# Scaling the queries on GpSimd and summing both parts of an output in one PSUM bank, in a chunked delta rule

## The chip, the cores and the metric

One Trainium2 chip, one core. The metric is the device time of one execution of the whole kernel, in microseconds (us); a version's time is the median over its executions.

## What is computed

The kernel is one layer of a decoder step: modulation, one input projection, a dilated sliding-window attention (mixer A), a gated delta rule (mixer B), gates, output projections and a LayerNorm, for one prompt of 2048 tokens and 8 sampled sequences of 8 tokens. The change concerns the delta rule of the prompt alone, with 6 heads of 128 x 128. Cut to what matters:

```python
def step(S, xs):
    q_i, k_i, u_i, w_i, G_i, a_i = xs
    v_new = u_i - jnp.einsum('bhck,bhkv->bhcv', w_i, S)
    o = jnp.einsum('bhck,bhkv->bhcv', q_i * jnp.exp(G_i)[..., None], S) + jnp.einsum('bhij,bhjv->bhiv', a_i, v_new)
    g_last = G_i[..., -1]
    S = S * jnp.exp(g_last)[..., None, None] + jnp.einsum(
        'bhck,bhcv->bhkv', k_i * jnp.exp(g_last[..., None] - G_i)[..., None], v_new)
    return S, o
```

`G` is the running sum of a head's log decays within a block, `a_i` the masked products of queries and keys. An output `o` has two parts: the queries, scaled by `exp(G)`, times the state `S`, and `a_i` times the new values.

## The kernel before

The prompt's delta rule is `delta_prompt` (16 blocks of 128 tokens, taken as 8 pairs). Every engine has its own program, written out by hand; semaphores alone order them, and each engine runs its instructions in program order. All five programs run the same loop `for it in ITS` over -2 to 7, one pair of blocks a turn, and work on three pairs at once: in turn `it`, blocks c = 2 it and c + 1 go through the recurrence with the state `S`, blocks b = 2 (it + 1) and b + 1 have their triangular system closed, and blocks a = 2 (it + 2) and a + 1 get their Gram products and masks.

What happens to a block, and where:

- SyncE loads keys and queries (`xkq`, `load_kq`, L2265 and L2266), values (`xv`, L2272), the rows of `G` broadcast to all partitions (`G_in`, `load_gates`, L2278). Before it loads rows for a later pair it waits for GpSimd's addition `G_used`.
- GpSimd adds the causal limit to the rows of `G` (`gates`, L2362), ScalarE exponentiates them into `ET` (`decays`, L2730).
- TensorE makes the Gram products (`grams`, L2415), VectorE masks them into `UA` (`mask`, L2629): `UA[.., 0, ..]` is the system, `UA[.., 1, ..]` is `a_i`.
- The diagonal 32 x 32 pieces of both blocks' systems are stored to DRAM by SyncE and GpSimd (`store_system`, L2254) and read back in another layout into `sub_u` (`load_system`, L2248), half by each. VectorE eliminates them (`solve`, in pieces 0 to 7, with `eliminate`'s products L1000 and subtractions L1003). `solve(it + 2, 0..2)` stands at the end of a turn, pieces 3 to 7 at the start of the next.
- The solved pieces go out to `w_d` (SyncE, L2287) and come back into `TT` (`load_solution`, L2240, four DMAs on SyncE and four on GpSimd). VectorE transposes them (`turn_diag`, L2649), TensorE and ScalarE close the blocks (`couple32` L2466, `close32`, `couple64`, `close64`, with the copies `keep32`, `put32`, `fill_T`, `keep64`, `put64`).
- The recurrence: `keys_state` (TensorE, `S` times keys into the banks C[0] and C[1], L2508), `residual` (VectorE, `rv`, L2661), `solved` (L2526), `new_values` (ScalarE, `vn`, L2812), `outputs` (keys times `vn` into C[0] and C[1], L2533, and `UA` times `vn` into C[2] and C[3], L2538), `state` (VectorE, the new `S`, L2670), with `fade` on ScalarE (L2802).
- The output: `queries_state` (TensorE, L2517) multiplies unscaled queries with `S` into C[2] and C[3]; `queries` (ScalarE, L2792, six copies a block, one scale a head) takes that out as `qs`, scaled by `exp(G)`; `outputs` then overwrites the same banks, and `result` (VectorE, L2677, two sums a block) adds bank and `qs` into `o_d`. GpSimd stores `o_d` (`store`, L2356).

The rows of `G` come from the stage before (the attention of the samples): VectorE copies them into `G_row` (L1763), GpSimd stores them (L1550), ScalarE issues the first two broadcast loads (L1888). In the stage before that, the attention of the prompt, TensorE waits for queries and keys of a group at its scores and for its values one step later (`v_in`).

## Time and profile before

| | |
|---|---|
| median of 3 executions | 2409.03 us (2405.67 to 2409.82) |
| the profiled execution: its own time | 2410.2 us |
| span of its instructions | 2408.4 us |
| mean granted TensorE clock | 0.972 |
| TensorE busy, whole span | 2283.0 us (95%) |
| VectorE busy | 1634.6 us (68%) |
| ScalarE busy | 1160.9 us (48%) |
| GpSimd busy | 375.0 us (16%) |
| the turns of the prompt's delta rule | from about 1600 to 1866 us of the span |

How to read the profile: times are us from the first instruction of the span, durations of single instructions are ns where a row says mean. PE is TensorE's matmuls, PEld its weight loads, DVE VectorE, ACT ScalarE, POOL GpSimd, SP SyncE; a q behind a name is the engine's sequencer, where DMAs are issued. L2677 is line 2677 of the kernel. Names stand as output<-inputs, with the numbers of buffers left out. In a timeline, neighbours of one line are merged (x6), and brackets give how long the engine was idle before and who released it. A busy TensorE is not TensorE at its peak, since matmuls are pipelined and their ends are modelled. Landing is the time from the issue of a DMA until its last byte has arrived.

### The profile page before, as it was taken

To read this page: it belongs to the slowest core of one execution; us is meant where nothing else is said; L and a number is where in the kernel's file an instruction comes from. 1 tells how busy PE (TensorE), PEld (TensorE's weight loads), DVE (VectorE), ACT (ScalarE), POOL (GpSimd) and SP (SyncE) were. 2 spreads that over 40 slices of the span, in tenths; PEclk is the share of its full clock that TensorE was granted. 3 is DMA by queue.
4 is the path that set the end of the run, shared out by engine and by line. 5 is a ranking of instruction groups with operands and counts; after the bars stand their busy time and mean duration, and the time that the engine had idled before them with its cause. 6 is when DMAs were issued, how large, how long until landed. Compare 5 with 4: busy or idle time off the path is not lost. (4 is left out here: it accounts for less than half of the span.)

```text
span 2408.4 us, 45037 instructions
## 1 busy us (share of the span) xinstructions
PE 2283.0 (95%) x16842; PEld 2042.8 (85%) x16842; DVE 1634.6 (68%) x4012; ACT 1160.9 (48%) x2450; POOL 375.0 (16%) x628
## 2 busy tenths in 40 slices
PE   5999999999999999999999989679998899999998
PEld 2778788888899999999999977458888699999786
DVE  5877776554363776767544479558896877777797
ACT  4444444444431544444444478437776533333554
POOL 0000000000111111110000000223321034445100
PEclk8999999999999999999999999879999799999999
DMA  7232323332522223233233366975565656567563
GB/s 268 97 114 97 114 100 111 105 107 97 199 101 88 94 93 111 103 106 106 96 108 109 110 251 212 326 215 156 152 182 190 200 168 211 188 190 239 185 216 124
DMA packets 258249, 363.56 MB, mean 151 GB/s; under 512 B 56934, under 2 KB 192718, under 8 KB 253552
## 3 DMA queue, kind: packets, MB, share of 16 engines
q1 hardware_dynamic: 199456, 224.11, 30.2%
q0 software_dynamic: 36560, 125.17, 13.6%
q10 hardware_dynamic: 22016, 11.40, 1.7%
q8 instruction: 134, 2.20, 0.4%
q14 instruction: 83, 0.68, 0.1%
HBM read 246.94 MB, written 113.68 MB: 150 GB/s over the span
## 5 line engine op out<-in xcount | busy, mean ns | idle before, releaser
L315 PE MATMUL ps_f<-m_lo,w_hi 128*128 128x272 f32 (+1 forms) x2436 | 789.1, 324 | 12.2 <-DVE m_lo L633 5.5
L315 PE MATMUL ps_f<-m_hi,w_hi 128*128 128x272 f32 (+1 forms) x2436 | 794.2, 326 | 0.0
L315 PE MATMUL ps_f<-m_hi,w_lo 128*128 128x272 f32 (+1 forms) x2436 | 785.1, 322 | 0.0
L315 PEld LDWEIGHTS ps_f<-m_lo,w_hi 128*128 128x128 f32 x2436 | 459.2, 188 | 52.7 <-issue 16.4
L315 PEld LDWEIGHTS ps_f<-m_hi,w_lo 128*128 128x128 f32 x2436 | 460.1, 189 | 37.1
L315 PEld LDWEIGHTS ps_f<-m_hi,w_hi 128*128 128x128 f32 x2436 | 459.1, 188 | 33.8
L697 DVE TENSOR_TENSOR stage<-partial,ps_f 128x512 f32<-128x512 f32 (+2 forms) x348 | 183.5, 544 | 309.8 <-PE ps_f L315 299.2
L448 ACT ACTIVATE partial<-ps_f 128x272 f32<-128x272 f32 (+1 forms) x348 | 161.0, 463 | 381.4 <-PE ps_f L315 380.1
L410 ACT ACTIVATE w_hi<-w_raw 128x512 fp32r<-128x512 f32 x348 | 212.3, 625 | 195.8 <-PE ps_f L315 113.6
L604 DVE TENSOR_TENSOR w_lo<-w_raw,w_hi 128x512 fp32r<-128x512 f32 x348 | 239.2, 688 | 84.1 <-ACT w_hi L410 80.5
L723 DVE SCALAR_TENSOR_TENSOR conv<-stage,side,conv 128x1024 f32<-128x1024 f32 x108 | 138.3, 1280 | 8.1 <-ACT conv L464 6.8
L66 PE MATMUL ps_f<-wv_lo,m_hi 128*128 128x256 f32 (+1 forms) x384 | 108.9, 284 | 3.7 <-DVE wv_lo L767 3.7
L67 PE MATMUL ps_f<-wv_hi,m_lo 128*128 128x256 f32 (+1 forms) x384 | 109.2, 284 | 0.0
L68 PE MATMUL ps_f<-wv_hi,m_hi 128*128 128x256 f32 (+1 forms) x384 | 108.7, 283 | 0.0
L67 PE MATMUL ps_fm<-u_hi,w_tail_lo 128*128 128x256 f32 (+1 forms) x336 | 97.2, 289 | 0.0
L67 PE MATMUL ps_fm<-u_first_hi,w_tail_lo 128*128 128x256 f32 x336 | 95.0, 283 | 0.0
L1424 ACT ACTIVATE probs<-probs,stats 128x128 f32<-128x128 f32 (+1 forms) x192 | 85.8, 448 | 14.3 <-DVE stats L1397 14.3
L910 POOL DMA_DIRECT2D scratch_conv_d<-conv x36 | 19.5, 540 | 429.7 <-ACT conv L470 423.0
L470 ACT ACTIVATE conv<-conv 128x1024 f32<-128x1024 f32 (+1 forms) x36 | 39.1, 1087 | 80.8 <-DVE conv L723 52.0
L66 PEld LDWEIGHTS ps_f<-wv_lo,m_hi 128*128 128x128 f32 x384 | 72.9, 190 | 4.1 <-DVE wv_lo L767 4.1
L1000 DVE TENSOR_TENSOR sub_prod<-sub_u,sub_w 96x60 f32<-96x60 f32 (+34 forms) x434 | 70.7, 201 | 3.7 <-issue 3.2
L68 PEld LDWEIGHTS ps_f<-wv_hi,m_hi 128*128 128x128 f32 x384 | 73.2, 191 | 0.0
(773 smaller groups left out, 4702.9 us busy)
## 6 DMA issues: line engine op xcount, KB each, us to landing
w_raw<-in_w_feat SPq DMA_DIRECT2D x58, 1024.0 KB, 5.9
gates<-scratch_g_d SPq DMA_DIRECT2D x56, 256.0 KB, 3.3
m_rows<-scratch_parts_d SPq DMA_DIRECT2D x16, 768.0 KB, 4.8
z_f<-scratch_z_d ACTq DMA_DIRECT2D x13, 768.0 KB, 5.6
scratch_conv_d<-conv POOLq DMA_DIRECT2D x18, 544.0 KB, 3.0
scratch_conv_d<-conv POOLq DMA_DIRECT2D x18, 512.0 KB, 2.9
kc<-in_k_cache SPq DMA_DIRECT2D x8, 1152.0 KB, 15.6
vc<-in_v_cache POOLq DMA_DIRECT2D x8, 1152.0 KB, 17.7
```

What stands on the lines that cost most here:

```text
L66: pe.matmul(out, ah, bl, start=start, stop=False)
L67: pe.matmul(out, al, bh, start=False, stop=False)
L68: return pe.matmul(out, ah, bh, start=False, stop=stop)
L315: last = pe.matmul(out[:, 0:n], l[:, cols], r, start=start and k == 0 and nth == 0, stop=k == KH - 1 and nth == 2, skip_group_check=not start)
L410: act.activation(wh[j][:, :], source(q, j), ACT.Copy).then_inc(w_hi_done[j], 1)
L448: act.activation(f[:, which, 0:n], src[:, 0:n], ACT.Copy).then_inc(put, 1)
L470: act.activation(conv[:, j, 0:n], conv[:, j, 0:n], ACT.Silu).then_inc(conv_silu, 1)
L604: put(dve.tensor_tensor(wl[j][:, :], source(q, j), f32(wh[j][:, :]), ALU.subtract), w_lo_done[j])
L697: last = dve.tensor_tensor(by_residue(x[:, S_PRE:S_PRE + PT], stride_of(q), HT * h + at, m), left[:, 0:m], right[:, 0:m], ALU.add)
L723: put(dve.scalar_tensor_tensor(out=conv[:, j, 0:PT], in0=x[:, n:n + PT], scalar=w, in1=conv[:, j, 0:PT], op0=ALU.mult, op1=ALU.add), conv_ ...
L1000: dve.tensor_tensor(prod[:, rows, 0:m], u[:, i:i + 1, i + 1:].broadcast_to(some), w[:, rows, i:i + 1].broadcast_to(some), ALU.mult).then_i ...
L1424: act.activation(own, own, ACT.Exp, bias=stats[:, x.g, y.b, head:head + 1], accum_out=stats[:, x.g, y.b:y.b + 1, HPG + head]).then_inc(exp ...
```

## The change

Three things change. ScalarE exponentiates the rows of `G` in place once, and stores them as `eG_rows` in DRAM. In the loop, SyncE loads these rows broadcast to all partitions, half a block (3 heads, 128x384) at a time, into two buffers `eG`, and GpSimd multiplies the queries in `xkq` by them in place (`fade_queries`); TensorE's product of queries and `S` waits for that. TensorE no longer overwrites that product by the product with the new values: it adds to it in the bank, and ScalarE, in place of VectorE, copies the bank into `o_d` (`result`). `queries` and `qs` go. To free semaphores, the attention's later groups wait for their values on the semaphore of their queries and keys.

```diff
@@ attention, TensorE
-        v_in = [sem(f"v_in{g}") for g in range(NG)]
+        v_in = [sem("v_in0")] + qk_in[1:]
-                    pe.wait_ge(qk_in[x.g], (128, 80)[x.g - 1])
+                    pe.wait_ge(qk_in[x.g], (128 + 64, 80 + 16)[x.g - 1])
-                if x.g and x.k == 0:
-                    pe.wait_ge(v_in[x.g], (64, 16)[x.g - 1])
@@ stage before, ScalarE
             act.wait_ge(row_out, 16)
+            link(act.activation(G_row[:, :], G_row[:, :], ACT.Exp))
+            act.dma_start(t["eG_rows"].rearrange("b (h p) -> (b h) p", p=P), G_row[:, :]).then_inc(pair["eG_out"], 16)
@@ delta_prompt, SyncE
+            def load_query_decays(c):
+                for z in range(2):
+                    if c:
+                        sp.wait_ge(q_faded, 2 * c + z - 1)
+                    some = t["eG_rows"][c, 3 * P * z:3 * P * (z + 1)]
+                    sp.dma_start(eG[z][:, :, :].rearrange("p h n -> p (h n)"), some.partition_broadcast(P)).then_inc(eG_in, 16)
             for it in ITS:
+                if it == -2:
+                    sp.wait_ge(pair["eG_out"], 16)
+                    load_query_decays(0)
+                if it >= 0 and has(it + 1):
+                    load_query_decays(2 * (it + 1))
...
                 if later(it + 2) and it >= 0:
                     system(it + 2)
+                if has(it + 1):
+                    load_query_decays(2 * (it + 1) + 1)
@@ delta_prompt, GpSimd
+            def fade_queries(c):
+                pool.wait_ge(gram, 3 * c + 3)
+                pool.wait_ge(eG_in, 32 * (c + 1))
+                for z in range(2):
+                    q = xkq[c % 8][:, H3[z], 1, :]
+                    pool.tensor_tensor(q, q, eG[z][:, :, :], ALU.mult).then_inc(q_faded, 1)
...
                 if has(it + 1):
                     load_solution(pool, it + 1, 1)
+                    fade_queries(2 * (it + 1))
...
                 if has(it + 3) and it + 3 > 1:
                     gates(2 * (it + 3)), gates(2 * (it + 3) + 1)
+                if has(it + 1):
+                    fade_queries(2 * (it + 1) + 1)
                 if has(it) and has(it + 1):
                     store(2 * it + 1)
@@ delta_prompt, TensorE: queries_state and outputs
+                    pe.wait_ge(q_faded, 2 * c + z + 1)
...
-                        last = pe.matmul(C[2 + z][:, h % 3, :], x[:, h, 1, :], S[:, h, :], start=True, stop=True)
+                        last = pe.matmul(C[2 + z][:, h % 3, :], x[:, h, 1, :], S[:, h, :], start=h % 3 == 0, stop=False)
...
-                    pe.wait_ge(qs_put, 2 * c + z + 1)
...
-                        last = pe.matmul(C[2 + z][:, h % 3, :], UA[c % 6][:, h, 1, :], vn[:, h, :], start=True, stop=True)
+                        last = pe.matmul(C[2 + z][:, h % 3, :], UA[c % 6][:, h, 1, :], vn[:, h, :], start=False, stop=h % 3 == 2)
@@ delta_prompt, VectorE: result(c), result(c + 1) and this go
-                    dve.tensor_tensor(o[c % 2][:, H3[z], :], C[2 + z][:, 0:3, :], qs[:, H3[z], :], ALU.add).then_inc(o_put, 1)
@@ delta_prompt, ScalarE
-            def queries(c):
...
-                        last = act.activation(qs[:, h, :], C[2 + z][:, h % 3, :], ACT.Copy, scale=cf("eG", c, h))
-                    last.then_inc(qs_put, 1)
+            def result(c):
+                if c >= 2:
+                    act.wait_ge(o_out[c % 2], 16 * (c // 2))
+                for z in range(2):
+                    act.wait_ge(Av, 2 * c + z + 1)
+                    act.activation(o[c % 2][:, H3[z], :], C[2 + z][:, 0:3, :], ACT.Copy).then_inc(o_put, 1)
-                    fade(c), new_values(c), queries(c)
+                    fade(c), new_values(c)
...
                 if has(it + 1):
                     values(b)
+                if has(it):
+                    result(c)
...
-                if has(it):
-                    queries(c + 1)
...
                     keep32(b)
                     values(b + 1)
+                if has(it):
+                    result(c + 1)
```

How the order moves, first on GpSimd, in a turn of `delta_prompt` with blocks a in the first `UA` buffers. `TT<-scratch_w_d` is `load_solution`, `scratch_u_d<-UA_first` `store_system`, `sub_u<-scratch_u_d` `load_system`, `ET_first<-G_first` `gates`, `scratch_o_d<-o_d` `store`. Before:

```order
L2240 DMA TT<-scratch_w_d 16x12x32 x4
L2254 DMA scratch_u_d<-UA_first 32x6x32 x2
L2356 DMA scratch_o_d<-o_d 128x768
L2254 DMA scratch_u_d<-UA_first 32x6x32 x2
L2248 DMA sub_u<-scratch_u_d 48x1024
L2362 TENSOR_TENSOR ET_first<-G_first,causal_T 128x768 x2
L2356 DMA scratch_o_d<-o_d 128x768
```

And changed:

```order
L2241 DMA TT<-scratch_w_d 16x12x32 x4
L2383 TENSOR_TENSOR xkq<-xkq,eG_row 128x3x128 x2
L2255 DMA scratch_u_d<-UA_first 32x6x32 x2
L2371 DMA scratch_o_d<-o_d 128x768
L2255 DMA scratch_u_d<-UA_first 32x6x32 x2
L2249 DMA sub_u<-scratch_u_d 48x1024
L2377 TENSOR_TENSOR ET_first<-G_first,causal_T 128x768 x2
L2383 TENSOR_TENSOR xkq<-xkq,eG_row 128x3x128 x2
L2371 DMA scratch_o_d<-o_d 128x768
```

Two products for block b stand between `load_solution` and `store_system`, two for block b + 1 behind `gates`.

On SyncE, from the end of a turn into the next. `eG_row` are the two buffers of decay rows. Before:

```order
L2254 DMA scratch_u_d<-UA 32x6x32 x4
L2248 DMA sub_u<-scratch_u_d 48x1024
L2278 DMA G_first<-scratch_G_rows 128x768 x2
L2265 DMA xkq_first<-scratch_conv_d 128x6x128
L2266 DMA xkq_first<-scratch_conv_d 128x6x128
```

And changed:

```order
L2255 DMA scratch_u_d<-UA 32x6x32 x4
L2249 DMA sub_u<-scratch_u_d 48x1024
L2286 DMA eG_row<-scratch_eG_rows 128x384 x4
L2279 DMA G_first<-scratch_G_rows 128x768 x2
L2266 DMA xkq_first<-scratch_conv_d 128x6x128
L2267 DMA xkq_first<-scratch_conv_d 128x6x128
```

Four loads of decay rows stand between the read of the systems and the loads for later blocks: two for block b + 1 and, each behind a wait for GpSimd's product with the rows that the buffer held, two for the next turn's first block.

## Rows read from the trace of the kernel before

**Rows 1.** Windows, one turn: us; busy us (count) of PE, PEld, DVE, ACT, POOL; clock; DMA.

```profile
1678.46:1709.62 31.16, 29.31 (x338) 26.72 (x337) 28.34 (x152) 23.33 (x78) 8.00 (x13) 1.00 0.60 162
```

**Rows 2.** Timeline of DVE in one turn: start us, us, what, [idle <-releaser].

```profile
1680.02 0.18 DVE L1000 TENSOR_TENSOR sub_prod<-sub_u,sub_w 96x31 f32<-96x31 f32 x1
1696.10 0.27 DVE L1003 TENSOR_TENSOR sub_w<-sub_w,sub_prod 96x8 f32<-96x8 f32 x2
1696.40 1.89 DVE L2629 TENSOR_TENSOR UA<-ps_a,ET_first 128x512 f32<-128x512 f32 x3
1698.21 1.01 DVE L2677 TENSOR_TENSOR o_d<-ps_c,qs 128x384 f32<-128x384 f32 x2
1702.71 2.29 DVE L2649 STREAM_TRANSPOSE T<-TT 32x192 f32<-32x192 f32 x6
1707.38 1.16 DVE L2677 TENSOR_TENSOR o_d<-ps_c,qs 128x384 f32<-128x384 f32 x2 [0.18 <-PE ps_c L2538]
1709.62 1.64 DVE L2661 SCALAR_TENSOR_TENSOR rv<-ps_c,coef,bv 128x128 f32<-128x128 f32 x6 [1.08 <-PE ps_c L2508]
```

**Rows 3.** Timeline of SP's DMA issues at the end of the systems.

```profile
1696.39 0.33 SPq L2287 DMA_DIRECT2D scratch_w_d<-sub_w  x1
1698.51 2.51 SPq L2240 DMA_DIRECT2D TT<-scratch_w_d  x4
```

**Rows 4.** Landing of SP's fourth `TT` read (issued 1700.41), by its line L2240.

```profile
DMA to landing us min/median/max: 2.3/2.3/2.3
```

**Rows 5.** Waits of DVE, 1617 to 1866: total us, times, longest.

```profile
DVE T L2649 <- DMA TT<-scratch_w_d: 5.7, 5, 4.1
```

**Rows 6.** Timeline of PE in the same turn.

```profile
1692.96 3.69 PE L2415 MATMUL ps_a<-xkq_first 128*128 128x256 f32 x16 [0.71 <-ACT k_dec L2738]
1703.89 0.21 PE L2466 MATMUL ps_a<-T,UA_first 32*32 32x32 f32 x1 [0.34 <-DVE T L2649]
1708.65 1.60 PE L2508 MATMUL ps_c<-S,xkq 128*128 128x128 f32 x12
```

**Rows 7.** Timeline of POOL, the turn before.

```profile
1667.52 2.19 POOL L2240 DMA_DIRECT2D TT<-scratch_w_d  x4 [18.89 <-DMA scratch_w_d<-sub_w]
1671.40 1.14 POOL L2254 DMA_DIRECT2D scratch_u_d<-UA_first  x2
1675.05 0.53 POOL L2248 DMA_DIRECT2D sub_u<-scratch_u_d  x1 [2.51 <-DMA scratch_u_d<-UA_first]
1675.59 3.58 POOL L2362 TENSOR_TENSOR ET_first<-G_first,causal_T 128x768 f32<-128x768 f32 x2
```

**Rows 8.** Groups of lines, ACT, 1500 to 1920: busy us, mean ns, idle us.

```profile
L2792 ACT ACTIVATE qs<-ps_c,coef 128x128 f32<-128x128 f32 x96 | 26.5, 378 | 5.6 <-PE ps_c L2517 5.6
L2812 ACT ACTIVATE vn<-ps_c 128x384 f32<-128x384 f32 x32 | 15.4, 529 | 1.4 <-PE ps_c L2526 1.3
```

**Rows 9.** Landings of POOL's `sub_u` reads L2248 issued at 1675.05, 1769.69, 1802.57.

```profile
DMA to landing us min/median/max: 3.1/3.1/3.1
DMA to landing us min/median/max: 4.4/4.4/4.4
DMA to landing us min/median/max: 6.4/6.4/6.4
```

**Rows 10.** Timelines of POOL and DVE at the overlap near 1711.

```profile
1707.89 0.53 POOL L2248 DMA_DIRECT2D sub_u<-scratch_u_d  x1 [4.09 <-DMA scratch_u_d<-UA]
1708.43 3.59 POOL L2362 TENSOR_TENSOR ET_first<-G_first,causal_T 128x768 f32<-128x768 f32 x2
1711.19 0.90 DVE L1000 TENSOR_TENSOR sub_prod<-sub_u,sub_w 96x31 f32<-96x31 f32 x1
```

**Rows 11.** SP's last loads of a turn: timeline, landing of 1687.19, GB/s 1648 to 1679.

```profile
1686.71 1.26 SPq L2272 DMA_DIRECT2D xv_first<-scratch_conv_d  x2
DMA to landing us min/median/max: 6.2/6.2/6.2
GB/s 242 139 159 115 234 352 333 346 364 326 334 324 329 270 293 294 163 19 3 0 0 21 0 211 42 0 52 66 83 123 116 388 162 36 0 53 227 222 5 190
```

More of the change, by code:

```diff
@@ L965, in first_pair @@
                 norm_in=sem("g_norm_in"), u_out=[sem(f"u_out{s}") for s in range(2)], sub_in=[sem(f"sub_in{s}0") for s in range(2)], att_out=sem("att_out"),
-                G_loaded=[sem(f"G_loaded{j}") for j in range(2)], sub_ready=sem("sub_ready0"), G_used=sem("G_used"), gram=sem("gram"),
+                G_loaded=[sem(f"G_loaded{j}") for j in range(2)], sub_ready=sem("sub_ready0"), eG_out=sem("eG_out"), G_used=sem("G_used"), gram=sem("gram"),
                 masked=sem("UA_done"), sub_step=sem("sub_step"), E_done=sem("E_done"), causal_in=sem("causal_in"))
@@ L2196, in delta_prompt @@
         sub_prod = sb("sub_prod", [NSUB, SUB // 2, SUB])
-        S, S_dec, rv, vn, qs, o = sb("S", HW), sb("S_dec", HW), sb("rv", HW), sb("vn", HW), sb("qs", HW), many("o_d", 2, HW)
+        S, S_dec, rv, vn, o = sb("S", HW), sb("S_dec", HW), sb("rv", HW), sb("vn", HW), many("o_d", 2, HW)
+        eG = many("eG_row", 2, [P, NHB // 2, P])
         gate = sb("gate_strips", [P, 2, P])
@@ L2219, in delta_prompt @@
         E_done, kd_put, bv_put, TT32, TT64 = pair["E_done"], sem("kd_put"), sem("bv_put"), sem("TT32"), sem("TT64")
-        qs_put, vn_put = sem("qs_put"), sem("vn_put")
+        eG_in, q_faded, vn_put = sem("eG_in"), sem("q_faded"), sem("vn_put")
         late.update(o_out=o_out, o_last=o_last, s_out=s_out, gate_out=gate_out, G_used=G_used, sub_out=sub_out, YT64=YT64)
@@ L2670, in state @@
                     dve.tensor_tensor(S[:, H3[z], :], C[z][:, 0:3, :], S_dec[:, H3[z], :], ALU.add).then_inc(S_put, 1)
-            def result(c):
-                if c >= 2:
-                    dve.wait_ge(o_out[c % 2], 16 * (c // 2))
-                for z in range(2):
-                    dve.wait_ge(Av, 2 * c + z + 1)
-                    dve.tensor_tensor(o[c % 2][:, H3[z], :], C[2 + z][:, 0:3, :], qs[:, H3[z], :], ALU.add).then_inc(o_put, 1)
             for it in ITS:
@@ L2696, in _ @@
                     mask(a)
-                if has(it):
-                    result(c)
                 if later(it + 2):
@@ L2710, in _ @@
                     state(c + 1)
-                    result(c + 1)
                 if it == NP2 - 1:
@@ L2784, in put64 @@
                                ACT.Copy, scale=-1.0).then_inc(TT64, 1)
-            def queries(c):
+            def result(c):
+                if c >= 2:
+                    act.wait_ge(o_out[c % 2], 16 * (c // 2))
                 for z in range(2):
-                    act.wait_ge(qS, 2 * c + z + 1)
-                    if c:
-                        act.wait_ge(o_put, 2 * (c - 1) + z + 1)
-                    for h in range(3 * z, 3 * z + 3):
-                        last = act.activation(qs[:, h, :], C[2 + z][:, h % 3, :], ACT.Copy, scale=cf("eG", c, h))
-                    last.then_inc(qs_put, 1)
+                    act.wait_ge(Av, 2 * c + z + 1)
+                    act.activation(o[c % 2][:, H3[z], :], C[2 + z][:, 0:3, :], ACT.Copy).then_inc(o_put, 1)
             def fade(c):
@@ L2832, in _ @@
                     first_exponentials(act, tail, 1)
-                if has(it):
-                    queries(c + 1)
                 if has(it + 1):
@@ L2846, in _ @@
                     values(b + 1)
+                if has(it):
+                    result(c + 1)
+                if has(it + 1):
                     if not has(it + 2):
@@ L2856, in _ @@
                     if not has(it + 2):
-                        queries(b), new_values(b)
+                        new_values(b)
                     keep64(b + 1)
@@ L4175, in program @@
         merge_and_finish(nc, t, eps_o, tail, s_kept)
-_SCRATCH = dict(G_rows=(NBLK, NHB * P), norm_d=(2 * NHB, NT), u_d=(NBLK // 2, P // SUB, 2 * NHB, SUB, SUB), w_d=(NBLK // 2, NSUB, SUB // 2 * SUB),
+_SCRATCH = dict(G_rows=(NBLK, NHB * P), eG_rows=(NBLK, NHB * P), norm_d=(2 * NHB, NT), u_d=(NBLK // 2, P // SUB, 2 * NHB, SUB, SUB), w_d=(NBLK // 2, NSUB, SUB // 2 * SUB),
                 gate_d=(NC, D), conv_d=(T_CONV, P, NT), q_d=(T_Q, P, NT), z_d=(T_ZA + T_ZB, P, NT), g_d=(T_G, P, NT),
```

## The prediction

> **What bounds the kernel now.** The change lives in the prompt's delta rule, some 260 us of the 2408, so I read that stretch alone. It runs in turns of two blocks. A turn is the time from one residual `rv<-ps_c` of an even block (L2661) to the next, 31.16 us, in which TensorE is busy 29.31, VectorE 28.34, ScalarE 23.33 and GpSimd 8.00 [rows 1]. Two engines look full, so shares settle nothing; the waits must be followed.
>
> On VectorE, the small systems (L1000/L1003) start at 1680.02 right behind a residual and run to 1696.37. Then come a mask, the sum `o_d<-ps_c,qs` of 1.01 us that the change removes, another mask and residual, and at 1702.71 the transposes of `TT` [rows 2]. The solved system leaves through DRAM: SyncE stores `w_d` at 1696.39 and issues the four reads into `TT` from 1698.51 to 1701.02 [rows 3]. The last, issued at 1700.41, lands 2.3 us later, at 1702.7 [rows 4]: the transposes start the moment it lands. The table of waits has the same releaser, a DMA, for 5.7 us in this stretch, 4.1 of them in one late turn [rows 5]. Behind the transposes TensorE couples at 1703.89, and reaches `S` times keys at 1708.65 [rows 6], which releases the residual at 1709.62 [rows 2].
>
> So one loop closes: residual 1.6, systems 16.3, DRAM round trip 6.3, transposes to coupling 1.2, TensorE 4.8, and 1.0 to the next residual. These add up to 31.2, the turn. Whatever runs beside this loop is free, and whatever enters it is paid.
>
> **The change, part by part.**
>
> *VectorE loses* 32 sums, two pairs a turn. The first pair (1.01) runs while the `TT` reads are in flight: without it VectorE waits 1.0 longer for the same landing. The second pair (1.16, at 1707.38) stands before the residual, which waits 1.08 us for TensorE anyway [rows 2]. Both: 0 on the loop.
>
> *ScalarE loses* 96 scaled copies of 378 ns and gains 32 plain copies, priced at 529 ns by the equal 128x384 copies `vn`: 26.5 us busy for 15.4 [rows 8], 1.4 less a turn, on an engine with 8 us to spare. It brings `k_dec` forward, for which TensorE waits 0.71 at the Gram products [rows 6]. That point hangs on no term of the loop: TensorE is earlier there and then waits for VectorE's masks and residual. 0. Where ScalarE now waits for the attention product with work behind it, at the two ends of the stage, I bound the effect by one pair of copies, 1 us either way, and take 0.
>
> *TensorE* issues the same products; summing in the bank saves it no instruction. Its new wait, on the scaled queries, is satisfied some 6 us early in the first block of a turn: the scaling is done 2.0 after the issue of the `TT` reads, about when the transposes start, and the product follows `S` times keys, 5.9 behind that start [rows 2, 6]. In the second block it is more. 0. The merged semaphores of the attention join transfers that are all issued long before their group. 0. The exponential of 96 rows and its store on ScalarE, once: 0, under 1.
>
> *GpSimd gains* 32 products of 128x384, two pairs a turn. No row has that shape. Half of the 128x768 addition (3.58 for two, so 1.8 each) [rows 7] gives 0.9, and the full one bounds it at 1.8; I take 1.0, near half, plus some start-up. So 2.0 a pair, and both pairs are badly placed.
>
> First pair: between the `TT` reads and the stores of `u_d`. GpSimd's last stores were issued by 1672.54 and its read into `sub_u` at 1675.05 [rows 7]. Both move 2.0 later. That read landed after 3.1 us [rows 9], at 1678.15, 1.87 ahead of the systems' start at 1680.02. Now SyncE issues 384 KB of decay rows (two of 128x384) directly beside it, and where other loads followed at once such a read took 4.4 [rows 9]. Landing becomes 1675.05 + 2.0 + 4.4 = 1681.45, 1.4 late. Bounds: 0.1 (3.1 kept) to 1.4.
>
> Second pair: behind the additions of `ET`, which themselves start 2.0 later: GpSimd is then occupied from 1677.6 to 1681.2 by additions and to 1683.2 by products, while the systems want VectorE from 1680.02. In the turn where this overlap exists already, the additions run to 1712.02 and the first L1000, at 1711.19, takes 0.90 instead of 0.18 and ends at 1712.09 [rows 2, 10]. It paid 0.72 for 0.83 of overlap. So I charge the whole overlap: 1683.2 - 1680.02 = 3.2, less 0.2 for an operation slipped in between, 3.0 a turn. The late landing lies inside these 3.0. Bounds: 0 (one occurrence proves little) to 3.2.
>
> The page "SBUF — State Buffer", section "Who interferes with whom", of the Trainium skill makes a rule of it: a VectorE instruction with two SBUF inputs contends with a GpSimd instruction that reads SBUF, and the loser blocks for the whole instruction. By that rule the overlap is charged in every turn, as in my sum; by the one row taken as chance, the sum would be the first rival's. The trace agrees with the rule at its one occurrence, 0.72.
>
> Turns: six systems start behind such additions. In the turn at 1707.89 GpSimd waited 4.09 for its stores [rows 10], so the burst ends at 1709.9 + 0.5 + 3.6 + 2.0 = 1716.0, 4.8 after 1711.19; less the 0.72 already paid and 0.2, 3.9. The sum is 5 x 3.0 + 3.9 = 18.9. The seventh has no additions, and its `sub_u` read, 6.4 us in flight beside big loads [rows 9], is relieved because those loads now wait for the scaling; a gain of up to 1.5 against 1.8 of overlap: 0.
>
> Sum: **+19 us**. The profiled execution took 2410.2, so 2429; against the median of 2409.0, **2428.0**.
>
> **Rivals.**
>
> *Landing only.* The overlap with GpSimd costs nothing and just `sub_u` is late: 6 x 1.4 = 8, so 2417. For it: one row of 0.90 in the whole stage. Against it: that operation ends 0.07 after GpSimd's.
>
> *Faster: VectorE is what is short.* If the transposes waited for VectorE's work and not for the landing, removing the first pair would give 1.0 in each of seven turns: -7, so 2402. It decides from the point where the last `TT` read lands before 1701.7, with GpSimd's products outside the systems. For it: 28.34 of 31.16 busy. Against it: landing at 1702.7 and start at 1702.71. "Perfetto Trace Analysis", section "Optimizing Scalar/DVE Operations", of the Trainium skill says that with VectorE saturated, moving work to ScalarE or even GpSimd may make sense, and warns of their common port in the same place; by its first half, both pairs would be worth 2.2 a turn, 17 in all, 2392.
>
> *No change.* The products fit the gaps, `sub_u` lands in time, nothing gained: 2409. Against it: a margin of 1.87 for 2.0 of new work.
>
> *Loads late as well.* SyncE's next decay rows wait for the second pair, and the loads of rows, keys, queries and values behind them. The last one, issued at 1687.19, landed after 6.2, at 1693.4 [rows 11]. It moves by 4.0 and, with 384 KB more at the 330 GB/s of such loads, by another 1.2, to 1698.6; the `w_d` store moves to 1699.4. 0.8 is left. In turns with less, the store queues behind the loads; at up to 1.5 in four turns, +6 on top: 2434.
>
> That the change does not do what it says: the sums could move from VectorE to a ScalarE that then blocks on the product with its queue behind it; 1 us at the ends is what I find room for.
>
> **How the numbers follow.** Forecast 0.50 (2420 to 2432), late loads too 0.12 (to 2438), landing only 0.18, no change 0.13, faster 0.07. The predicted time is the forecast's, 2428.0. The range has to leave out at most 2 in 10: from 2411, which cuts off the faster case and most of no change, to 2438. 0.2%, about what a measurement of this kernel can tell from no change, is 4.8 us. Faster 0.07, same 0.13, slower 0.80.
>
> **What would show each step.** Right: turns of about 34 us; L1000 operations of 1 us where GpSimd's products run; VectorE's wait for `TT` up by about 1 a turn; `o_d` copies of about 0.53 on ScalarE; GpSimd's products near 1.0, its last `u_d` store 2.0 later against the landing of `TT`; TensorE's busy time unchanged and its idle time up by 3 a turn. Wrong: no long L1000 (then landing only), a product far from 1.0, or transposes that start without waiting for the landing.

## The result, and the profile after

The changed kernel takes **2431.6 us** (median of 4 executions, 2429.5 to 2437.5) against 2409.4 (4, 2405.7 to 2410.4) of the kernel before, measured beside it: a ratio of 1.0090, 95% interval 1.0076 to 1.0105, or 18 to 25 us more. The profiled execution's span is 2427.7 us, 19.3 more than the 2408.4 of before; TensorE's mean granted clock is 0.971 (0.972).

Windows of two neighbouring turns, from residual to residual, to be held against [rows 1]: us, then busy us (count) of PE, PEld, DVE, ACT and POOL, the granted clock, the DMA share and GB/s.

```profile
1718.50:1752.43 33.93, 30.43 (x338) 27.69 (x337) 27.82 (x148) 21.92 (x70) 12.03 (x16) 0.95 0.64 169
1686.11:1718.50 32.39, 28.91 (x338) 26.57 (x337) 27.50 (x149) 21.93 (x70) 11.69 (x17) 1.00 0.59 170
```

These two turns are 2.8 and 1.2 us longer than 31.16, though VectorE and ScalarE have less to do in them (28.34 and 23.33 before). GpSimd has more: 12 in place of 8. TensorE makes the same 338 matmuls, in the first of them at a granted clock of 0.95.

VectorE's timeline through one such turn, start, duration and idle time with its releaser, beside [rows 2]:

```profile
1686.11 1.64 DVE L2685 SCALAR_TENSOR_TENSOR rv<-ps_c,coef,bv 128x128 f32<-128x128 f32 x6 [2.42 <-PE ps_c L2532]
1687.67 0.73 DVE L1000 TENSOR_TENSOR sub_prod<-sub_u,sub_w 96x31 f32<-96x31 f32 x1
1688.43 0.92 DVE L1003 TENSOR_TENSOR sub_w<-sub_w,sub_prod 96x31 f32<-96x31 f32 x1
1689.39 0.19 DVE L1000 TENSOR_TENSOR sub_prod<-sub_u,sub_w 96x30 f32<-96x30 f32 x1
...
1705.23 3.68 DVE L2653 TENSOR_TENSOR UA<-ps_a,ET_first 128x512 f32<-128x512 f32 x6
1708.83 1.63 DVE L2685 SCALAR_TENSOR_TENSOR rv<-ps_c,coef,bv 128x128 f32<-128x128 f32 x6
1711.58 2.29 DVE L2673 STREAM_TRANSPOSE T<-TT 32x192 f32<-32x192 f32 x6 [1.12 <-DMA TT<-scratch_w_d]
1714.85 1.23 DVE L2694 TENSOR_TENSOR S<-ps_c,S_dec 128x384 f32<-128x384 f32 x2 [0.97 <-PE ps_c L2558]
1718.50 1.64 DVE L2685 SCALAR_TENSOR_TENSOR rv<-ps_c,coef,bv 128x128 f32<-128x128 f32 x6 [2.42 <-PE ps_c L2532]
1721.19 0.19 DVE L1000 TENSOR_TENSOR sub_prod<-sub_u,sub_w 96x31 f32<-96x31 f32 x1 [1.05 <-issue]
```

The removed sums have turned into waiting: 1.12 for the landing of `TT`, where the first pair stood, and 2.42 instead of 1.08 for `S` times keys, where the second stood. From transposes to residual it is 6.92 us, as before. The new costs are elsewhere. The first two operations of the systems take 0.73 and 0.92 us instead of 0.18 and 0.19, and the next systems begin 1.05 late. The profile names no releaser for that (`issue`); GpSimd's read into `sub_u`, issued at 1716.95, landed 4.2 us later, at 1721.1, just before they begin.

GpSimd's timeline of the same stretch, beside [rows 7]:

```profile
1675.90 1.96 POOL L2383 TENSOR_TENSOR xkq<-xkq,eG_row 128x384 f32<-128x384 f32 x2
...
1682.68 0.53 POOL L2249 DMA_DIRECT2D sub_u<-scratch_u_d  x1 [2.03 <-issue]
1683.22 3.59 POOL L2377 TENSOR_TENSOR ET_first<-G_first,causal_T 128x768 f32<-128x768 f32 x2
1687.36 1.95 POOL L2383 TENSOR_TENSOR xkq<-xkq,eG_row 128x384 f32<-128x384 f32 x2 [0.55 <-DMA eG_row<-scratch_eG_rows]
```

The two long VectorE operations (1687.67 to 1688.40, 1688.43 to 1689.36) lie on GpSimd's second pair (1687.36 to 1689.31): each ends within 0.1 us of the end of one product.

SyncE's issues in the first turn show a third cost:

```profile
1613.12 8.72 SPq L2286 DMA_DIRECT2D eG_row<-scratch_eG_rows  x4
1621.88 0.90 SPq L2279 DMA_DIRECT2D G_first<-scratch_G_rows  x2
...
1630.99 1.47 SPq L2273 DMA_DIRECT2D xv_first<-scratch_conv_d  x2
1632.50 1.39 SPq L2295 DMA_DIRECT2D scratch_w_d<-sub_w  x1
```

The third and fourth loads of decay rows wait for GpSimd's second pair, and hold everything behind them until 1621.88. The values are issued at 1630.99, the store of `w_d` right behind them, and by its line it takes up to 5.5 us to land:

```profile
DMA to landing us min/median/max: 2.0/2.1/5.5
```

And a fourth, in the windows of the turn at 1671 (columns as above):

```profile
1668.00:1671.00 3.00, 1.28 (x12) 1.08 (x10) 3.00 (x29) 3.00 (x12) 0.00 (x0) 1.00 1.06 269
1671.00:1674.00 3.00, 1.88 (x5) 1.52 (x6) 2.83 (x8) 0.20 (x1) 0.30 (x1) 0.57 0.33 93
1674.00:1678.00 4.00, 4.00 (x16) 3.64 (x15) 2.75 (x8) 0.00 (x0) 3.99 (x7) 0.50 0.34 62
```

```profile
1672.12 3.78 PE L2439 MATMUL ps_a<-xkq 128*128 128x256 f32 x8 [2.85 <-DVE UA_first L2653]
1675.70 2.71 PE L2542 MATMUL ps_c<-S,xkq_first 128*128 128x128 f32 x12
1675.94 0.69 DVE L2653 TENSOR_TENSOR UA_first<-ps_a,ET_first 128x512 f32<-128x512 f32 x1 [1.02 <-PE ps_a L2439]
```

TensorE sat idle for 2.85 us until the systems were done and VectorE could mask. In that window the granted clock is 0.57 and in the next 0.50, the lower of the two levels (1.2 GHz). Eight Gram products take 3.78 us, twelve products with queries 2.71; at full clock in the turn of [rows 6] sixteen Gram products took 3.69, and twelve products of that size 1.60. VectorE's last mask waited 1.02 us for those Gram products, the residual stands behind it, and `S` times keys came 1.1 late.

To see where the 19.3 us lie, I split every turn of both traces at the same events (start and end of the systems, landing of `w_d`, transposes, residual; each read from the timelines and landings) and added up the differences over the seven turns, in us:

| stretch of the loop | after minus before | largest in one turn |
|---|---|---|
| systems (start of the first L1000 to end of the last L1000) | +9.1 | 16.69 to 18.94 |
| end of the last L1000 to landing of `w_d` | +5.5 | 2.49 to 5.89 |
| landing of `w_d` to transposes | +0.6 | |
| transposes to residual | +5.9 | 6.92 to 8.55 |
| residual to next systems (landing of `sub_u`) | +1.9 | |
| ahead of the first turn | -3.8 | |
| behind the last residual | +0.1 | |

The last L1003 ends 0.2 us behind the last L1000, so systems of 16.1 us here are the 16.3 of the prediction. The +1.9 is a net figure: in three turns the next systems begin 1.1 to 2.8 later, in one 3.3 earlier.

Each column is one execution, and the ends vary from one to another: over the profiled executions of the experiments the -3.8 runs from -5.3 to +1.4, the +0.1 from -0.6 to +5.7. The medians differ by 22 and the two traces by 19 because the profiled execution was the longest of four before and the shortest of four after.

### The profile page after: what moved, and what is told of

It is laid out like the page before. It is cut to its first block and busy times, and to the rows that moved or that the text cites. A ratio compares the mean times of both kernels' runs of the same rounds, so it can differ in the third digit from the quotient of the medians.

```text
span 2427.7 us, 45023 instructions
## 1 busy us (share of the span) xinstructions
PE 2287.0 (94%) x16842; PEld 2049.7 (84%) x16842; DVE 1627.9 (67%) x3980; ACT 1150.0 (47%) x2387; POOL 405.6 (17%) x660
## 5 line engine op out<-in xcount | busy, mean ns | idle before, releaser
L1000 DVE TENSOR_TENSOR sub_prod<-sub_u,sub_w 96x60 f32<-96x60 f32 (+34 forms) x434 | 75.7, 212 | 5.4 <-issue 4.9
L1003 DVE TENSOR_TENSOR sub_w<-sub_w,sub_prod 96x60 f32<-96x60 f32 (+34 forms) x434 | 75.1, 211 | 0.5
## 6 DMA issues: line engine op xcount, KB each, us to landing
vc<-in_v_cache POOLq DMA_DIRECT2D x8, 1152.0 KB, 16.1
```

The lines of the kernel that those rows point to most:

```text
L1000: dve.tensor_tensor(prod[:, rows, 0:m], u[:, i:i + 1, i + 1:].broadcast_to(some), w[:, rows, i:i + 1].broadcast_to(some), ALU.mult).then_i ...
L1003: dve.tensor_tensor(w[:, rows, i + 1:], w[:, rows, i + 1:], prod[:, rows, 0:m], ALU.subtract).then_inc(step, 1)
```

## The experiments

Each was timed in 5 rounds beside the kernel before. Ratios are to that kernel. A time in us is the run's own median; a difference to the kernel before is the ratio less 1, times 2409. "Over the turns" means the sum over the seven turns of the profiled execution against before, as in the table; one execution can lie some us off its run's median (7 in run 4). Diffs are against the changed kernel.

**1. The sum in the bank alone.** The loads of decay rows, GpSimd's products and TensorE's wait for them are gone; the queries enter unscaled.

```diff
-                    load_query_decays(0)
-                if it >= 0 and has(it + 1):
-                    load_query_decays(2 * (it + 1))
...
-                if has(it + 1):
-                    load_query_decays(2 * (it + 1) + 1)
...
-                    fade_queries(2 * (it + 1))
...
-                if has(it + 1):
-                    fade_queries(2 * (it + 1) + 1)
...
-                    pe.wait_ge(q_faded, 2 * c + z + 1)
```

> The changed kernel without the scaling of the queries: no loads of decay rows, no products on GpSimd, no wait for them on TensorE (the queries enter unscaled); what stays is the sum in the bank, the plain copies on ScalarE and VectorE's 32 sums less. Theory (those sums stood beside the landing of TT and a wait for TensorE, and the 6 us that the run with products of one column still cost were the loads of decay rows, by their order on SyncE): 2406 to 2412, the transposes again 0.02 after the landing of TT. Rival (VectorE was short of time): 2404 or less. Rival (the 6 us were the copy on ScalarE, or idle stretches of TensorE that ScalarE's shorter work opens): 2414 or more.

Measured: 2412.0 us, ratio **0.9996** (0.9981 to 1.0010), no change. VectorE's timeline in one of its turns:

```profile
1694.54 3.68 DVE L2644 TENSOR_TENSOR UA<-ps_a,ET_first 128x512 f32<-128x512 f32 x6
1698.14 1.63 DVE L2676 SCALAR_TENSOR_TENSOR rv<-ps_c,coef,bv 128x128 f32<-128x128 f32 x6
1700.88 2.29 DVE L2664 STREAM_TRANSPOSE T<-TT 32x192 f32<-32x192 f32 x6 [1.12 <-DMA TT<-scratch_w_d]
1704.15 1.23 DVE L2685 TENSOR_TENSOR S<-ps_c,S_dec 128x384 f32<-128x384 f32 x2 [0.97 <-PE ps_c L2549]
1707.80 1.64 DVE L2676 SCALAR_TENSOR_TENSOR rv<-ps_c,coef,bv 128x128 f32<-128x128 f32 x6 [2.42 <-PE ps_c L2524]
1709.36 0.20 DVE L1000 TENSOR_TENSOR sub_prod<-sub_u,sub_w 96x31 f32<-96x31 f32 x1
```

The systems before these began at 1678.16, so the turn is 31.20 us against 31.16: 2.2 us of work less a turn on VectorE, and all of it is waiting now. The rival of a short VectorE is out.

One wait of TensorE has grown as well. Ahead of the coupling it was idle for 0.34 us in [rows 6]; here it is idle for 1.2 to 1.8, since VectorE's masks and residual come earlier and the landing of `TT` does not. In one turn a lower clock stood behind that wait (timeline, then a window, columns as above):

```profile
1733.43 0.21 PE L2482 MATMUL ps_a<-T,UA 32*32 32x32 f32 x1 [1.47 <-DVE T L2664]
1734.00:1737.00 3.00, 3.00 (x16) 3.00 (x16) 0.89 (x3) 2.28 (x8) 1.37 (x2) 0.52 0.41 97
```

From transposes to residual that turn took 8.55 us in place of 6.92, with no product and no load of decay rows in the kernel. In the last turn the landing of `w_d` was 1.6 later as well. The medians show no cost, but such lateness in a single turn does not by itself point to GpSimd or the loads.

**2. Products of one column.** The loads come back, with all waits; GpSimd's products shrink to 128x3, so only one column of each head is scaled.

```diff
-                    q = xkq[c % 8][:, H3[z], 1, :]
-                    pool.tensor_tensor(q, q, eG[z][:, :, :], ALU.mult).then_inc(q_faded, 1)
+                    q = xkq[c % 8][:, H3[z], 1, 0:1]
+                    pool.tensor_tensor(q, q, eG[z][:, :, 0:1], ALU.mult).then_inc(q_faded, 1)
```

> GpSimd's products take one column of each head (128x3) in place of 128x384; waits, loads of decay rows and everything else stay; the queries are scaled in that column alone. Theory (the added time is what GpSimd's 64 us of products do to VectorE's systems, to the stores of u_d and, through longer idle stretches, to TensorE's clock): 2409 to 2413, no L1000 or L1003 above 0.5 us in the stage, no idle stretch of TensorE above 1.5 us ahead of the Gram products, granted clock 1.0 there. Rival (the decay rows' 6 MB of loads cost by themselves, delaying the stores of w_d, 5.5 us by the trace of after): 2415 to 2418. Rival (copying the bank on ScalarE holds something up): 2420 or more.

Measured: 2416.9 us, ratio **1.0023** (1.0014 to 1.0033), 5.5 us. My theory gave 0 to 4 and the rival of the loads 5 to 8: the rival is right for this part. Systems are at 16.1 to 16.4 everywhere; the landing of `w_d` is again late, 6.1 us over the turns, and transposes to residual 4.8. So the loads, with their waits, cost even beside products of next to nothing (0.20 us each). Run 1, without both, cost nothing.

**3 and 4. One pair at a time.** `n` is the number of columns multiplied; the first of the two has `n = 1 if c % 2 else P`, the second `n = 1 if c % 2 == 0 else P`.

```diff
-                    q = xkq[c % 8][:, H3[z], 1, :]
-                    pool.tensor_tensor(q, q, eG[z][:, :, :], ALU.mult).then_inc(q_faded, 1)
+                    n = 1 if c % 2 else P
+                    q = xkq[c % 8][:, H3[z], 1, 0:n]
+                    pool.tensor_tensor(q, q, eG[z][:, :, 0:n], ALU.mult).then_inc(q_faded, 1)
```

> The products of the first block of a turn (ahead of the stores of u_d) stay whole, those of the second (behind the additions) shrink to one column. Theory (the second pair costs most: in the trace of after each turn's systems take 1.2 to 2.2 us longer, 9.1 in sum, and TensorE's lower clock behind them 5.9 more): 2415 to 2419, systems of 16.1 to 16.8. Rival (it is the lateness of the u_d stores and of the read of sub_u, so the first pair): 2427 or more.

> The other half: the first pair shrinks to one column, the second stays whole. The additions and the second pair then start 2.0 us earlier against the systems. Theory: the overlap with the systems is less but not gone, since the pair still ends some 2 us behind the systems' start: about one blocked product and two VectorE operations of about 0.9 a turn, 2420 to 2427. Rival (the first pair is what costs): 2413 or less.

Measured: first pair only **1.0062** (1.0046 to 1.0077), 15 us; second pair only **1.0047** (1.0030 to 1.0064), 11 us. Over the 5.5 of the loads, the first pair is worth 9 and the second 6; with both, 5.5 + 9 + 6 = 21, near the 22 of the whole. I had put the weight the other way round: run 3's median, 2426.5, is above its theory and just under its rival's 2427, while run 4's, 2422.7, is in its theory's range. The traces tell them apart. With the first pair only, systems take 16.0 to 16.1 in the six turns after the first (17.6 there, beside the additions), and in six turns they start only when `sub_u` lands, up to 1.9 us behind the residual. With the second pair only, just one turn starts late, by 0.4, and systems take 17.4 to 17.6 in four turns. The intervals of the two runs overlap, so their order is not shown, but neither is small.

**5. Memsets in the place of the second pair.**

```diff
-                    q = xkq[c % 8][:, H3[z], 1, :]
-                    pool.tensor_tensor(q, q, eG[z][:, :, :], ALU.mult).then_inc(q_faded, 1)
+                    n = 1 if c % 2 else P
+                    q = xkq[c % 8][:, H3[z], 1, 0:n]
+                    last = pool.tensor_tensor(q, q, eG[z][:, :, 0:n], ALU.mult)
+                    if c % 2:
+                        last.then_inc(tiny_done, 1)
+                        pool.wait_ge(tiny_done, 2 * (c // 2) + z + 1)
+                        for k in range(6):
+                            last = pool.memset(eG[z][:, k // 2, 64 * (k % 2):64 * (k % 2) + 64], 0.0)
+                    last.then_inc(q_faded, 1)
```

> As e2, but GpSimd fills the time of each product of the second pair with six memsets of 128x64 that read nothing, behind the product of one column. Theory (a VectorE instruction with two SBUF inputs is held for the length of a GpSimd instruction that reads SBUF): as e2 within 3 us, systems of 16.1 to 16.8, no VectorE operation of 0.9. Rival (any work of GpSimd at this place, by its occupation or its writes, slows VectorE and delays what stands behind it): 2428 or more, L1000 or L1003 longer beside the memsets.

Measured: **1.0068** (1.0054 to 1.0082), 1.2 us of the median above run 3, so within the 3 us, though both lie above the 2415 to 2419 that I expected. GpSimd and VectorE where they overlap:

```profile
1725.66 0.20 POOL L2385 TENSOR_TENSOR xkq<-xkq,eG_row 128x3 f32<-128x3 f32 x1 [0.79 <-DMA eG_row<-scratch_eG_rows]
1725.92 0.58 POOL L2390 MEMSET eG_row<- 128x64 f32 x6
1726.46 0.20 POOL L2385 TENSOR_TENSOR xkq<-xkq,eG_row 128x3 f32<-128x3 f32 x1
1726.72 0.58 POOL L2390 MEMSET eG_row<- 128x64 f32 x6
```

```profile
1725.82 0.18 DVE L1003 TENSOR_TENSOR sub_w<-sub_w,sub_prod 96x30 f32<-96x30 f32 x1
1726.04 0.29 DVE L1000 TENSOR_TENSOR sub_prod<-sub_u,sub_w 96x29 f32<-96x29 f32 x2
1726.26 0.28 DVE L1003 TENSOR_TENSOR sub_w<-sub_w,sub_prod 96x29 f32<-96x29 f32 x2
```

Right under the memsets the eliminations keep their pace (two merged operations in 0.28, 0.18 each). Under the full products of the changed kernel 13 eliminations, one to a product, took 0.73 to 1.03 us. That GpSimd is busy is therefore not enough. But a memset here takes 0.15 us and a product 1.00, so this run alone does not tell reading from length. The trace of the kernel before does, ahead of the first turn, where one long memset lies over eliminations with two inputs in SBUF:

```profile
1589.39 1.38 POOL L2364 MEMSET TT<- 128x1536 f32 x1 [7.10 <-PE ps_so L1616]
1589.67 0.36 DVE L1000 TENSOR_TENSOR sub_prod_s<-sub_u,sub_w 96x68 f32<-96x68 f32 x2
1589.95 0.35 DVE L1003 TENSOR_TENSOR sub_w<-sub_w,sub_prod_s 96x68 f32<-96x68 f32 x2
```

The memset lasts 1.38 us, and the pairs under it take 0.36 and 0.35; the same shapes take 0.36 (from 1623.84) and 0.36 (from 1624.12) in the turns. No elimination under it is held. What holds VectorE is a GpSimd operation that reads SBUF, until that operation ends. By "SBUF — State Buffer", "Who interferes with whom", of the Trainium skill, a VectorE instruction with two SBUF inputs contends with a GpSimd instruction that reads SBUF, but "not with one that only writes it"; both halves agree with the traces, 0.9 us against 0.18.

**6. The decay rows behind the loads.** On SyncE the load for the next turn's first block, which waits for the second pair, moves behind the loads of rows, keys, queries and values.

```diff
                 if it == -2:
                     ...
                     load_query_decays(0)
-                if it >= 0 and has(it + 1):
-                    load_query_decays(2 * (it + 1))
...
                 if later(it + 2) and it + 2 > 1:
                     load_v(it + 2)
+                if it >= 0 and has(it + 1):
+                    load_query_decays(2 * (it + 1))
```

> The changed kernel, but SyncE issues the decay rows of the next turn's first block, which wait for GpSimd's second pair, behind the loads of rows, keys, queries and values, and not ahead of them. Theory (this wait pushes those loads late, so that the store of w_d lands after 3.7 to 5.5 us instead of 2.1 in two turns, with a lower clock behind it): 2425 to 2428, w_d landed at most 2.6 behind the systems in the turns of the stage. Rival (the loads' volume and not their order is what delays the store): 2430 to 2434, and the first pair itself waits for its rows.

Measured: 2427.6, **1.0073** (1.0059 to 1.0087), 4 us below the changed kernel, though the two intervals overlap. The landing of the `w_d` store by its line, now:

```profile
DMA to landing us min/median/max: 2.0/2.1/2.6
```

It is the order and not the volume that made the store late: over the turns its share falls from +5.5 to +0.3, and transposes to residual from +5.9 to +1.7. Of these 9 us the median shows at most some 4, since the systems then wait more for `sub_u` (+4.7 in place of +1.9) and take longer themselves (+10.5 in place of +9.1).

**7. The first pair behind the stores.** GpSimd stores `u_d` first and scales in its wait for their landing, ahead of the read of `sub_u`.

```diff
                     load_solution(pool, it + 1, 1)
-                    fade_queries(2 * (it + 1))
...
                     store_system(pool, 2 * (it + 2) + 1, 1)
+                if has(it + 1):
+                    fade_queries(2 * (it + 1))
+                if later(it + 2):
                     load_system(pool, it + 2, 1)
```

> The changed kernel, but GpSimd's first pair stands behind the stores of u_d, in its wait of 2.5 to 4 us for their landing, in front of the read of sub_u. Theory (what the first pair costs is the delay of those stores, 10 us by the run without the first pair's opposite): the read goes out at its time of before, 2422 to 2427; the second pair still overlaps the systems. Rival (the first pair costs by other ways, as the decay rows that come later): 2430 or more.

Measured: 2424.2, **1.0056** (1.0043 to 1.0068), 8 us below the changed kernel. Over the turns the wait for `sub_u` goes from 1.9 us above before to 2.4 below, and the systems from +9.1 to +5.6. The landing of `w_d` (+3.7 in place of +5.5) and transposes to residual (+2.1 in place of +5.9) fell too, so the trace does not put the whole gain on the stores of `u_d`.

**8. The queries ahead.** TensorE's product of queries and `S` for the second block, which now needs no bank from VectorE, fills the idle stretch.

```diff
+                if has(it) and it < NP2 - 2:
+                    queries_state(c + 1)
                 if later(it + 2) and it >= 0:
                     grams(a + 1, (1, 2))
                 if it == NP2 - 2:
                     gates()
-                if has(it):
+                if has(it) and it >= NP2 - 2:
                     queries_state(c + 1)
```

> The changed kernel, but TensorE's product of the second block's queries and S goes ahead of the last two parts of the Gram products, which wait for VectorE's first mask: 1.5 us of work moves into the idle stretch of 1.5 to 4.6 us there. Theory (idle stretches of TensorE at that place are followed by a granted clock of 0.5 to 0.8, which makes S times keys late by 0.7 to 1.6 us in the turn): three or four turns give back about 1 each, 2426 to 2429. Rival (the late S times keys has another cause, or the clock falls all the same): 2431 to 2433.

Measured: 2435.2, **1.0109** (1.0093 to 1.0124): not faster, and above both ranges. In several turns the idle stretch was only moved, to the wait for `TT`; transposes to residual is +6.8 over the turns in place of +5.9, late by 3.0 in one turn, 1.6 in another and 2.2 in the last.

**9. A filler.** The same product is done twice, the first time as a filler ahead of the Gram products; `again` leaves out its signal, and the second overwrites it.

```diff
+                if has(it) and it < NP2 - 2:
+                    queries_state(c + 1, again=True)
                 if later(it + 2) and it >= 0:
                     grams(a + 1, (1, 2))
```

> The changed kernel, with TensorE's product of the second block's queries and S done once more than needed: 1.5 us of extra matmuls in the idle stretch ahead of the last two parts of the Gram products, its result being overwritten by the same product at its own place. Theory (idle stretches of 2.8 to 4.6 us there are followed by a granted clock of 0.5 to 0.8, which makes S times keys late): the transposes-to-residual time is 6.9 in the turns whose only idle stretch was this one, 2427 to 2431 in spite of the added work. Rival (the clock has nothing to do with it): 2431 to 2434, the residuals as late as in the changed kernel.

Measured: 2436.7, **1.0103** (1.0085 to 1.0121): a miss on the time. On the clock the trace agrees with the theory. Windows and TensorE's timeline at the place shown above:

```profile
1676.00:1679.00 3.00, 1.81 (x10) 1.47 (x9) 2.96 (x13) 1.01 (x4) 0.00 (x0) 1.00 0.26 73
1679.00:1683.00 4.00, 4.00 (x33) 3.78 (x31) 3.09 (x9) 1.38 (x6) 3.81 (x6) 1.00 0.30 55
```

```profile
1674.91 1.50 PE L2542 MATMUL ps_c<-S,xkq_first 128*128 128x128 f32 x12
1677.60 1.99 PE L2439 MATMUL ps_a<-xkq 128*128 128x256 f32 x8 [1.19 <-DVE UA_first L2656]
1679.43 1.50 PE L2542 MATMUL ps_c<-S,xkq_first 128*128 128x128 f32 x12
```

With 1.19 idle instead of 2.85 the clock stays at 1.00, and the same products take 1.99 and 1.50 in place of 3.78 and 2.71. In the second to fifth of the seven turns transposes to residual is 6.92. The length of the idle stretch does not decide it alone, though. In the sixth turn of the same execution TensorE was again idle for 2.85 behind the filler, and the clock stayed at 1.00:

```profile
1814.94 1.99 PE L2439 MATMUL ps_a<-xkq 128*128 128x256 f32 x8 [2.85 <-DVE UA L2656]
1815.00:1818.00 3.00, 3.00 (x20) 2.79 (x21) 3.00 (x6) 0.00 (x0) 0.00 (x0) 1.00 0.43 106
```

Transposes to residual gave back 1.7 us over the turns, but systems, `w_d` and `sub_u` took back more than that in the profiled execution, and the medians show no gain. What the lower clock is worth in time is therefore not shown by itself.

**10. The three moves together** (6, 7 and 8).

> The three moves together. If the causes are separate: 2412 to 2419, what is left being the second pair's overlap with the systems, 1.3 us a turn. If they hide one another (a wait shortened in one place shows in the next): 2420 or more. Faster than 2409 would need the plain copy or TensorE's order to give something, which nothing so far shows.

Measured: 2414.2, **1.0021** (1.0013 to 1.0029), 5 us above before. What stays are the systems, +7.4 over the turns, with one held operation for each product, and the landing of `TT`, +1.9; the other stretches are at or below their times of before. VectorE's start of the systems in one turn:

```profile
1678.44 0.91 DVE L1000 TENSOR_TENSOR sub_prod<-sub_u,sub_w 96x31 f32<-96x31 f32 x1
1679.39 0.92 DVE L1003 TENSOR_TENSOR sub_w<-sub_w,sub_prod 96x31 f32<-96x31 f32 x1
```

**11. All products outside the systems.** The first pair runs while `w_d` is being stored, the second in the wait for the stores of `u_d`; SyncE's rows for the second block go around the reads into `TT`, and those for the first block of the next turn behind the loads, as in run 6.

```diff
@@ SyncE, solution(p)
                 sp.dma_start(t["w_d"][p], sub_w[p % 2][:, :, :].rearrange("p c r -> p (c r)")).then_inc(sub_out, 16)
+                load_query_decays(2 * p + 1, (0,))
                 load_solution(sp, p, 0)
+                load_query_decays(2 * p + 1, (1,))
@@ SyncE, the loop
-                if it >= 0 and has(it + 1):
-                    load_query_decays(2 * (it + 1))
...
                     load_v(it + 2)
+                if it >= 0 and has(it + 1):
+                    load_query_decays(2 * (it + 1))
...
-                if has(it + 1):
-                    load_query_decays(2 * (it + 1) + 1)
@@ GpSimd
+                    pool.wait_ge(sub_step, SUB_STEPS * (it + 2))
+                    fade_queries(2 * (it + 1))
                     load_solution(pool, it + 1, 1)
-                    fade_queries(2 * (it + 1))
...
                     store_system(pool, 2 * (it + 2) + 1, 1)
+                if has(it + 1):
+                    fade_queries(2 * (it + 1) + 1)
+                if later(it + 2):
                     load_system(pool, it + 2, 1)
...
-                if has(it + 1):
-                    fade_queries(2 * (it + 1) + 1)
```

> The changed kernel with all of GpSimd's products out of the time in which VectorE eliminates: the first pair behind a wait for the end of the systems, during the 2.1 us in which w_d is stored, in front of the reads into TT; the second behind the stores of u_d, in the wait for them; SyncE issues one half of its decay rows between the store of w_d and the reads into TT, the other behind those, and the rows of the first block behind the loads, as in the run that moved them. Theory: systems back at 16.0 to 16.2, no VectorE operation of 0.9, u_d and sub_u at their times of before: the time of before within 4 us, 2406 to 2413, and 2 to 8 below the run with three moves. Rival (the products' delay of the TT reads, or 192 KB of rows beside the round trip of w_d, puts on the critical loop what it takes off the systems): 2414 or more, with landings of w_d or TT later by 0.5 us or more a turn. Rival that the earlier end of ScalarE's and VectorE's parts now shows: below 2405.

Measured: ratio **1.0009** (0.9998 to 1.0021), so 0 to 5 us: no difference from before that can be told. By the ratios it is 3 us below run 10, by the medians 0.4, and the intervals overlap, so the two are not told apart. The median, 2413.8, lies 0.8 above the range that I expected; the systems are back at 16.0 to 16.1 in four turns, and the landing of `TT` is 1.4 later over the turns. GpSimd in one turn:

```profile
1698.73 1.96 POOL L2383 TENSOR_TENSOR xkq<-xkq,eG_row 128x384 f32<-128x384 f32 x2 [15.83 <-DVE sub_w L1003]
1701.02 2.22 POOL L2241 DMA_DIRECT2D TT<-scratch_w_d  x4 [0.34 <-DMA scratch_w_d<-sub_w]
...
1706.96 1.95 POOL L2383 TENSOR_TENSOR xkq<-xkq,eG_row 128x384 f32<-128x384 f32 x2 [0.88 <-DMA eG_row<-scratch_eG_rows]
1710.18 0.55 POOL L2249 DMA_DIRECT2D sub_u<-scratch_u_d  x1 [1.27 <-DMA scratch_u_d<-UA]
```

The first pair ends 0.34 before GpSimd could have read anyway. Two turns measure 31.07 and 31.10 us, the turn of before. No elimination is held by a product; three are by the additions, as one was before.

**12. The same with the queries ahead**, by the edit of run 8.

> The same, and the second block's product of queries and S ahead of the last two parts of the Gram products. If TensorE's idle stretch in front of these is what lowers its clock in the run without it, this is 1 to 4 us faster than that run; if no idle stretch over 1.5 us is left there, or the clock is 1.0 there anyway, the same within 1.5 us.

Measured: ratio **1.0007** (0.9991 to 1.0022), the same as run 11. Whether TensorE's order matters there stays open within 3 us.

## Why the prediction was right, point by point

The sign, the size and the place were right: 2428.0 forecast, 2431.6 measured, inside 2411 to 2438. That the sum came out so near is in part luck: it charged 18.9 us to the systems, which took 9.1 more, and left out the 13.9 us of the next four rows of the table.

- **VectorE's sums are free: right.** Run 1 shows it for the time, 0.9996. The second pair's gap was 1.08 and is now 2.42, the first's 1.12 new. The second rival, 2402, fell with it. "Perfetto Trace Analysis", "Optimizing Scalar/DVE Operations", of the Trainium skill says that with VectorE saturated it may make sense to move work off it. The trace does not agree that it was: 28.34 busy of 31.16 [rows 1] did not make it the bound, and 2.2 us a turn less on it gave nothing. Not foreseen was that TensorE then runs ahead and idles longer before the coupling, with a lower clock behind it in one turn of run 1.
- **ScalarE and the plain copies: right**, 532 ns measured for 529 from [rows 8]. That `k_dec` comes forward costs nothing, as run 1 shows.
- **GpSimd's product: right**, 1.00 us.
- **A held VectorE operation for each product: right in kind, too large in size.** The term was 3.0 a turn, 3.9 in the slow one; measured, systems grow by 1.2 to 1.5 in four turns, 2.3 in the first, 0.7 in the slow one and 0.7 in the last, where I had 0; 9.1 in sum instead of 18.9. The step that failed is the 3.2 us of overlap. I moved the burst by 2.0 and left the start of the systems where it was. But that start moves too, by the late residual or the late `sub_u`: in the turn shown, additions end at 1686.82, before the systems' 1687.67, and only the pair of products, to 1689.31, lies on them.
- **The late landing of `sub_u` lies inside the 3.0: wrong.** It delays the systems' start and then the products hold them as well. Run 3 against run 2 puts 9 us on the first pair, which the sum had at nothing of its own. The late starts are of the size forecast (1.1 in two turns, 2.8 in a third, for 1.4). The seventh systems, forecast at 0, began 3.3 earlier and took 0.7 longer.
- **Late loads: given as a rival at 0.12, they happened**, with the mechanism as written (the decay rows' wait for the second pair pushes the loads, and the store lands late behind the values): 5.5 us over the turns where the rival had 6, 3.4 of them in one turn. In run 6 they are down to 0.3. They belong to the forecast, not beside it.
- **"TensorE is earlier there and then waits", 0: wrong in the changed kernel as a whole.** TensorE waited 1.5 to 4.6 us at its Gram products in six turns and up to 3.6 for the transposes, with a lower clock behind those of 2.4 us and more, and transposes to residual grew by 0 to 1.6 a turn, 5.9 in sum. Nothing in the prediction covers it. How much of it is time of its own stays open (runs 1 and 9).

Of the landing-only rival, 2417, the mechanism is there, but it is one of four. "No change", 2409, is what the kernel gives once its products and loads stand elsewhere (run 11).

## What to carry to other kernels

Work that is taken from a busy engine is worth what the wait behind it leaves, not its busy time: follow the loop that closes, and look at what releases each end. Work that is put on an idle engine costs by its place: the same 32 products cost 16 us ahead of stores and on top of VectorE's two-input operations, and no more than 5, their loads included, in two waits of the same engine with the loads moved too. When a burst is moved against a chain, move the chain by its own new delays first and only then read off the overlap.

## What the runs showed of the hardware

- A GpSimd product of 128x384 in SBUF (1.00 us) holds one VectorE operation with two SBUF inputs until it ends, from 0.18 to 0.9 or 1.0 us; six memsets of 128x64 in a row (0.58 us) hold none, and neither does one memset of 128x1536 (1.38 us).
- In the turn shown TensorE was idle for 2.85 us; from 1671 to 1678 the granted clock was 0.57 and 0.50, and matmuls took 1.8 to 1.9 times as long as in the run in which a filler cut the stretch to 1.19 and the clock stayed at 1.00. A stretch of 2.85 behind the same filler left it at 1.00 too, and one of 1.47 in run 1 was followed by 0.52.
- The store of `w_d`, issued by SyncE 1.5 us behind the first of two loads of values, landed after 5.5 us instead of 2.1.
